# The opening of a hybrid encoder kernel: the first projection moves ahead of the taps, the residual's scaling and the mask loads move back

**Profiler page.** The page is one execution under the profiler, slowest core; times in us unless marked ns, Lnnn a source line. Parts: engine busy times, 40 slices in busy tenths (PEclk is TensorE's granted clock), DMA queues, the critical chain, the costliest instruction groups (busy, mean ns, idle before and its releaser), DMA issues. The chain is left out here.

```text
span 1612.0 us, 22127 instructions
## 1 busy us (share of the span) xinstructions
PE 1446.7 (90%) x8098; PEld 906.7 (56%) x8098; DVE 865.2 (54%) x1744; ACT 343.9 (21%) x743; POOL 177.1 (11%) x194
## 2 busy tenths in 40 slices
PE   7799899999999999999998789994799999689990
PEld 5368586685776867858777543333544454543330
DVE  1775766756757667567674731116336446731116
ACT  3222222222222222312212111111322222111110
POOL 0200202002011020020100110003000000110004
PEclk9899999999999999999999799996999999799995
DMA  6682212102121021020422279975021117179964
GB/s 192 185 285 67 92 40 79 37 15 91 39 65 39 26 78 39 23 68 0 163 73 96 87 289 393 413 296 175 0 64 49 36 38 280 70 274 397 412 251 166
DMA packets 125948, 221.00 MB, mean 137 GB/s; under 512 B 11760, under 2 KB 59184, under 8 KB 125888
## 3 DMA queue, kind: packets, MB, share of 16 engines
q1 hardware_dynamic: 110848, 172.91, 30.7%
q10 hardware_dynamic: 10112, 29.36, 4.9%
q0 software_dynamic: 4928, 17.89, 3.1%
HBM read 182.86 MB, written 37.29 MB: 137 GB/s over the span
## 5 line engine op out<-in xcount | busy, mean ns | idle before, releaser
L449 PE MATMUL bank<-xT,wgu 128*128 128x512 f32 x448 | 210.4, 600 | 0.0
L1651 PE MATMUL bank<-wgu,moe_xgT 128*32 128x512 f32 x1536 | 170.3, 594 | 6.3 <-DVE moe_xgT L1870 5.1
L490 PE MATMUL bank<-wd,oT 128*128 128x512 f32 x256 | 117.9, 602 | 2.2 <-ACT oT L832 1.3
L531 PE MATMUL bank<-wd,xT 128*128 128x256 f32 x512 | 115.7, 379 | 0.0
L449 PEld LDWEIGHTS bank<-xT,wgu 128*128 128x128 f32 x448 | 78.1, 191 | 64.3 <-issue 63.6
L1651 PEld LDWEIGHTS bank<-wgu,moe_xgT 128*32 128x32 f32 x1536 | 50.4, 110 | 107.9 <-issue 105.8
L1009 DVE SCALAR_TENSOR_TENSOR wgu<-bank,taps,wgu 128x510 f32<-128x510 f32 (+1 forms) x128 | 95.1, 744 | 17.6 <-ACT wgu L856 9.1
L531 PEld LDWEIGHTS bank<-wd,xT 128*128 128x128 f32 x512 | 96.7, 190 | 12.8
L1874 DVE TENSOR_TENSOR moe_hid<-moe_silu,bank 128x256 f32<-128x256 f32 x24 | 10.1, 421 | 167.8 <-ACT moe_silu L1736 167.8
L1674 PE MATMUL bank<-wd,moe_hidT 128*32 128x512 f32 x768 | 88.7, 602 | 6.3 <-issue 3.2
L1132 DVE TENSOR_TENSOR wgu<-wgu,bank 128x512 f32<-128x512 f32 x112 | 73.9, 683 | 8.8 <-PE bank L594 3.4
(11 more groups left out here) (323 smaller groups left out, 2356.6 us busy)
## 6 DMA issues: line engine op xcount, KB each, us to landing
wgu<-moe_w_gate SPq DMA_DIRECT2D x32, 1024.0 KB, 12.8
wgu<-moe_w_up SPq DMA_DIRECT2D x32, 1024.0 KB, 14.7
wd<-moe_w_down SPq DMA_DIRECT2D x32, 1024.0 KB, 15.1
wgu<-dn_w_in SPq DMA_DIRECT2D x32, 512.0 KB, 3.9
slots_y<-moe_y_rows ACTq DMA_DIRECT2D x24, 512.0 KB, 6.6
slots_x<-gains SPq DMA_DIRECT2D x1, 9984.0 KB, 42.2
wd<-dn_w_in SPq DMA_DIRECT2D x8, 1024.0 KB, 5.2
wd<-dn_w_out ACTq DMA_DIRECT2D x16, 512.0 KB, 3.7
```

Of the source, the lines that this page charges most:

```text
L449: mm = pe.matmul(bank[:], wqkv[:, ct, k], xT[:, k], start=k == 0, stop=k == KD - 1)
L490: mm = pe.matmul(ps[uses.at[f"{name}{n}"][0]][:], oT[:, h, tt], wo[:, h, half * 512:(half + 1) * 512], start=h == 0, stop=h == 1)
L531: mm = pe.matmul(bank[:, (n % 2) * 256:(n % 2) * 256 + 256], xT[:, k, tt * P:(tt + 1) * P], wz[:, k], start=k == 0, stop=k == KD - 1)
L1651: mm = pe.matmul(ps[2][seats].rearrange("p (a f) -> p a f", a=2), xgT[:, j % ROW_BUFS, k, seats], wgu[:, e % RING, :, k], start=k == 0, st ...
```

**Starting point.**

- median of three executions: 1610.11 us
- profiled execution, its own time: 1614.32 us
- span of the profile: 1612.0 us
- TensorE busy: 1446.7 us, 90%
- VectorE busy: 865.2 us, 54%
- ScalarE busy: 343.9 us, 21%
- mean granted clock of TensorE: 0.953 of full speed

**Reference program.**

```python
h = x @ w_in                                    # x: 512 tokens x 1024
qkv, z, b, a = jnp.split(h, [...], axis=-1)     # q, k: 8 heads of 128; v, z: 16 of 128
qkv = jax.nn.silu(_short_conv(qkv, conv_w))     # 5 taps along the tokens, per channel
beta = jax.nn.sigmoid(b)
g = -jnp.exp(a_log) * jax.nn.softplus(a + dt_bias)   # log decays, two directions
...                                             # chunked delta rule in both directions
x = _layernorm(DEEPNORM_ALPHA * x + y, ln1_g, ln1_b)
```

**Patch.** Four pieces of work change their place; none is added or left out. TensorE makes the first projection directly behind the gates' products and turns the taps after it, ahead of the sums of the log decays. VectorE's copy of the turned taps moves up accordingly. ScalarE scales the residual behind the first tanh. SyncE issues the two mask loads behind the taps.

```diff
--- before.py
+++ after.py
@@ -355,10 +355,6 @@
                     sp.wait_ge(zs_ready, n * 2)
                 sp.dma_start(wz[:], w_dram[:, :, at(Z_OFF + n * 2 * P, 2 * P)]).then_inc(z_in, 16)
 
-            for d in range(2):
-                mask = dram["const"][:, (C_SB, C_SF)[d]:(C_SB, C_SF)[d] + P].rearrange("p (a n) -> p a n", a=1).to_broadcast([P, TT, P])
-                sp.dma_start(later[:, d].rearrange("p (t n) -> p t n", t=TT), mask).then_inc(later_in, 16)
-
             def load_spans(n):
                 at = slice(2 * n, 2 * n + 2) if isinstance(n, int) else bass.ds(2 * n, 2)
                 sp.wait_ge(dec_ready, n * 2)
@@ -370,6 +366,9 @@
             tap_rows = cw_dram.rearrange("j (c n) -> (j c) n", n=P)
             sp.dma_start(tapr[:, 0], tap_rows[0:P]).then_inc(taps_in, 16)
             sp.dma_start(tapr[0:4 * NK, 1], tap_rows[P:5 * 4 * NK]).then_inc(taps_in, 16)
+            for d in range(2):
+                mask = dram["const"][:, (C_SB, C_SF)[d]:(C_SB, C_SF)[d] + P].rearrange("p (a n) -> p a n", a=1).to_broadcast([P, TT, P])
+                sp.dma_start(later[:, d].rearrange("p (t n) -> p t n", t=TT), mask).then_inc(later_in, 16)
             sp.dma_start(c[:, C_ROW:], dram["const"][:, C_ROW:]).then_inc(rows_in, 16)
             load_z(0, False)
             load_w(1, True)
@@ -463,12 +462,16 @@
                 mm.then_inc(full[6], 1)
 
 
-            pe.wait_ge(taps_in, 32)
-            pe.wait_ge(ba_ready, 1)
-            pe.transpose(ps[2][:, 0:P], tapr[:, 0], ident)
-            pe.transpose(ps[2][:, P:5 * 4 * NK], tapr[0:4 * NK, 1], ident[0:4 * NK, 0:4 * NK]).then_inc(full[2], 1)
+            def turn_taps():
+
+                pe.wait_ge(taps_in, 32)
+                pe.wait_ge(ba_ready, 1)
+                pe.transpose(ps[2][:, 0:P], tapr[:, 0], ident)
+                pe.transpose(ps[2][:, P:5 * 4 * NK], tapr[0:4 * NK, 1], ident[0:4 * NK, 0:4 * NK]).then_inc(full[2], 1)
+
             for ct in range(4):
                 if ct == 1:
+                    turn_taps()
                     log_sums()
                 pe.wait_ge(w_in[ct], 16)
                 b = ct % 2
@@ -845,9 +848,6 @@
                     take_o()
 
             take_gates(0)
-            for tt in range(TT):
-                act.wait_ge(xT_ready, 2 * tt + 2)
-                act.mul(res[:, tt], res[:, tt], ALPHA).then_inc(res_scaled, 1)
 
             def first_tap(ct):
                 b, k = F.at[f"proj{ct}"]
@@ -862,6 +862,10 @@
                 else:
                     decays(0)
                 act_silu(0, ct)
+                if ct == 0:
+                    for tt in range(TT):
+                        act.wait_ge(xT_ready, 2 * tt + 2)
+                        act.mul(res[:, tt], res[:, tt], ALPHA).then_inc(res_scaled, 1)
             prepare(FIRST_HEAD, -1, 0, lambda: None)
             prepare_late(FIRST_HEAD, -1, 0)
             body(0, FIRST, True)
@@ -961,6 +965,8 @@
             dve.wait_ge(gates_ready, 1)
             step(nc.vector.tensor_tensor(tmp[:, 2], tmp[:, 2], tmp[:, 3], ALU.add))
             nc.vector.scalar_tensor_tensor(out=gt[:, GRAW], in0=tmp[:, 2], scalar=-1.0, in1=grid(bvec[:, 0]), op0=ALU.mult, op1=ALU.mult).then_inc(raw_ready, 1)
+            dve.wait_ge(full[2], 2)
+            nc.vector.tensor_copy(tap_all[:].rearrange("p j c -> p (j c)"), ps[2][:, 0:5 * 4 * NK]).then_inc(taps_kept, 1)
             dve.wait_ge(full[3], 1)
             step(nc.vector.tensor_copy(tmp[:, 0].rearrange("p t g -> p (t g)"), ps[3][:, 0:P]))
             nc.vector.tensor_copy(tmp[:, 3].rearrange("p t g -> p (t g)"), ps[3][:, P:2 * P]).then_inc(dve_sums, 1)
@@ -1017,8 +1023,6 @@
                 dve.wait_ge(th_ready, n * 4 + ct + 1)
                 nc.vector.scalar_tensor_tensor(out=conv[:, ct], in0=th[:, ct % 2], scalar=1.0, in1=conv[:, ct], op0=ALU.add, op1=ALU.mult).then_inc(silu_ready, 1)
 
-            dve.wait_ge(full[2], 2)
-            nc.vector.tensor_copy(tap_all[:].rearrange("p j c -> p (j c)"), ps[2][:, 0:5 * 4 * NK]).then_inc(taps_kept, 1)
             for ct in range(4):
                 convolve(None, 0, 0, ct, first=True)
                 if ct:
```

**Effect.** Run time went down by 0.59%.

The changed kernel takes 1603.27 us (1600.58 to 1605.39, seven executions) against 1611.39 us (1609.75 to 1615.75, seven) of the kernel before: a ratio of 0.9941, with a 95% interval of 0.9929 to 0.9953. By the ratio that is 9.5 us, between 7.6 and 11.4; the two medians are 8.1 us apart. Predicted were 1600 us, between 1596 and 1605, and a gain of 10.0 us: the time lies in the range, 3.3 us above the forecast.

What follows compares the result with a forecast made beforehand. TensorE was taken to set the pace in the opening, standing still twice with half clock after each. Gains of 3.3 + 2.2 + 2.9 + 1.6 = 10.0 us took 1610.1 to 1600.1 us; predicted 1600, range 1596 to 1605.

Steps and rivals of the forecast that it cites:

- The first standstill: Opening, TensorE before the taps' turning: running the first projection there removes the 3.3 us wait for the taps' load.
- the clock behind it: First projection, at half clock after the wait for the taps: 9.23 us should become 7.03, counted as 2.2 us.
- The second standstill: Opening, TensorE before the third projection: moving four residual scalings (3.89 us) on ScalarE removes a 2.9 us wait.
- its clock term: Last two projections, at half clock after the wait for the bank: 15.67 us should become 14.06, counted as 1.6 us.
- The mask loads: Opening's loads: with the two masks moved behind them, the first projection's weights come earlier than before; no term in the sum.
- The feared slowdown: First scan, near 41 us: late masks hold vector work and later projections; 20 us late gives about 1620 us; chance slower 0.03.
- The sum: Opening's four projections: two waits and the half clock behind each, 10.0 us together, ending near 50 instead of 60 us.
- the rest moves as a block: After the projections: tanh, scans, norms and the heads' loop, released by their results, should move together.

**Why the prediction was right.**

**The cause.** The kernel became 9.5 us faster by its ratio of 0.9941 (0.9929 to 0.9953), and 8.1 us by the medians, 1603.27 against 1611.39 us. The forecast was 1600 us, 1596 to 1605, a gain of 10.0 us. The kernel is faster because TensorE no longer stands still twice in the opening: 3.3 us while it waited for the load of the taps, 2.9 us while it waited for the first convolution to free its PSUM bank. The half clock that followed each of them in the trace of the kernel before went with them.

**The first standstill: right.** The prediction said that the first projection, put ahead of the taps' turning, would run while the taps land, and would take about 7.0 us instead of 9.2. It starts at the end of the gates' products, and takes 7.09 us. With the turning alone put back the standstill came back at 2.06 us, the projection took 8.83 us, and the kernel's ratio to the one before went back to 0.9970 (0.9959 to 0.9981). With the old order kept and the standstill filled by four unused products, the projection took 7.13 us: its slowness came from the standing still ahead of it, not from its place (one execution). Both terms of the sum, the wait and the clock behind it, are borne out: 3.3 and 2.1 us, where 3.3 and 2.2 were counted.

**The second standstill: right in its cause, its clock term less sure.** The prediction said that ScalarE's four scalings of the residual held the first convolution, and that behind the first tanh they would be hidden. They run from 36.3 to 40.2 us, while ScalarE would otherwise wait for the third projection at 42.1 us. With the scaling alone put back, the 2.94 us wait returned and the ratio was 0.9963 (0.9949 to 0.9977). The sum also counted 1.6 us for half clock behind this wait. In the kernel before that is what the trace shows: 15.67 us for the last two projections. But with the scaling alone put back, and with the first wait filled by unused products, a standstill of the same 2.94 us was followed by 13.97 us, at full clock. So the term was read rightly from one execution, and it is not a constant of such a wait; whether the other executions of the kernel before lost it too is not shown.

**The mask loads: neutral.** The prediction counted nothing for them in the sum, and in the new order they brought nothing: put back ahead of the weights, the ratio was 0.9942 (0.9922 to 0.9961). In the old order of TensorE their place does count: with the taps turned first again but the masks behind them, the wait for the taps was 2.06 us and not 3.3. The feared slowdown, masks landing after the first scan wants them, did not come. The first scan did wait 0.7 us, but by the trace for the rows of the gates, not for the masks, and with the masks loaded early again it still waited 0.5 us for those rows. TensorE lost nothing by it: no wait interrupts its three last projections.

**The sum.** The pieces by the two timelines are 3.3 + 2.1 + 2.9 + 1.8 = 10.1 us, the last from the 15.67 us of the last two projections against two thirds of the 20.77 us that the last three now take. With some half microsecond from an earlier start of the gates' products and a little from the turning of the taps at full clock, the projections' end moves 11.1 us. Then 0.7 us is lost, in scores that ran longer at half clock, so that the head loop starts 10.4 us earlier. That the sum of 10.0 us comes so close is in part luck: it counted neither these small gains nor this loss, and they nearly cancel. Put back one at a time, the turning, the scaling and the mask loads return 4.2, 3.5 and 0.4 us of the opening's 9.9 us; the second half clock, 1.8 us, came back in none of these runs. That the rest moves as a block holds for the first stretch: the first turning behind the head loop, half a kernel later, started 893.8 us into the span before and 883.8 us after, 10.0 us apart. The two profiled executions end 12.5 us apart. Of the further 2.5 us, 2.2 come in the experts of the first layer, which the change does not touch: the starts of its counting of tokens are 10.3 us apart (921.1 and 910.8 us), those of its closing sums 12.5 us (1099.8 and 1087.3 us). The experts' second products there took 45.2 us before and 43.5 after; the trace of the kernel before has a wait of 1.99 us ahead of some of them and then a clock of 0.70 from 1030 to 1035 us. One profiled execution of each kernel does not show whether that belongs to the change, and the medians, 8.1 us apart, do not bear it out.

**What half clock is.** In the kernel before, the granted clock is 0.50 from 23.5 to 28.4 us, the lower of the two levels (1.2 of 2.4 GHz), behind 3.3 us of waiting, and 0.99 from 28.4 to 34.3 us, while the engine works on. The Trainium skill, in "TensorE: Matmul & The Clock Gate", Part 1, says that the default state is throttled and activity releases it; this trace agrees for the first standstill (0.50, then 0.99). The runs with full clock behind 2.94 us show that a standstill does not always bring the lower level.

**What to carry to other kernels.**

On an engine that runs its instructions in order, look for one that waits for a load while work with its operands in place stands behind it, and exchange the two; here that was worth the wait of 3.3 us and 2.1 us of half clock. If nothing can be exchanged, unused products in the wait also kept the clock up, in the one execution tried. Follow a wait for a free buffer back to the reader, and then to what the reader's own supplier does first: the 2.9 us on TensorE were four scalings on ScalarE that nobody needed yet. Count the wait as sure, and the clock behind it as something that one trace shows and the next may not.

**What the runs showed of the hardware that was not expected.**

- A standstill of TensorE of 2.94 us was followed by half clock in the kernel before (15.67 us for two projections, mean clock 0.64 over the first 4.8 us) and by full clock with the scaling alone put back and with the first wait filled (13.97 us, clock 1.00), while a shorter one of 2.06 us, with the taps turned first again, was followed by half clock (8.83 us for one projection instead of 7.09, mean clock 0.65 from 21.8 to 26.7 us). Length alone does not decide it here; what does stays open.
- The first scores of the opening, which come behind two more waits, took 2.59 us in the kernel before, 3.34 in the changed one, 3.58 with the taps turned first again and 3.75 in the three others, with the same instructions, so that up to 1.2 us of a gain ahead of them was given back.
